# Forget gate ahead of the short convolution, another order of branch products, another order of modulation tiles

## What was changed

Three edits. The head takes the tiles of `w_ada` in the order 0, 2, 1, 3, so that shift and scale of the first four chunks are made before those of the last four, each half with its own bank, additions and scaling. The class that holds a merge gets an order of its products; the first merge takes two pairs of branch 0, then the same two pairs of branch 1, and so on, while the other merges keep their order. In the second layer the forget gate is written before the convolution.

```diff
 # the merges: the loop over (pair, branch) becomes a loop over m.order
+        self.order = order or [(p, b) for p in range(DC // 2) for b in range(len(branches))]
...
-    for p in range(DC // 2):
-        for b, br in enumerate(m.branches):
-            i = p * len(m.branches) + b
+    for i, (p, b) in enumerate(m.order):
+        br = m.branches[b]
...
 # first layer
-    ], k.ins["w_out"][0])
+    ], k.ins["w_out"][0], order=[(p + q, b) for p in (0, 2) for b in range(2) for q in range(2)])
...
 # head
+MOD_ORDER = (0, 2, 1, 3)
...
-            for u in range(MOD_TILES):
+            for u in MOD_ORDER:
                 sp.dma_start(k.slot(u, TILE), columns(k.ins["w_ada"], 0, TILE)(u)).then_inc(k.w_landed[u], 16)
...
-            for u in range(MOD_TILES):
+            for at, u in enumerate(MOD_ORDER):
                 pe.wait_ge(k.w_landed[u], 16)
                 modulation_products(k, cw, k.slot(u, TILE), u).then_inc(k.tile_done[u], 1)
-                if u:
-                    turn_rows(u - 1)
-                if u == 2:
-                    turn_x()
-            turn_rows(MOD_TILES - 1).then_inc(k.products, 1)
+                if at == 1:
+                    turn_rows(0)
+                if at == 2:
+                    turn_rows(1).then_inc(k.products, 1)
+                    turn_x()
+            turn_rows(2)
+            turn_rows(3).then_inc(k.products, 1)
...
-            for u in range(0, MOD_TILES, 2):
+            for u in MOD_ORDER[0::2]:
                 act.wait_ge(k.tile_done[u], 2)
                 nc.scalar.copy(rows[:, u * TILE:(u + 1) * TILE], k.ps[:, u, :]).then_inc(k.activations, 1)
-            act.wait_ge(k.vectors, MOD)
             for c in (2, 3, 6, 7):
                 act.wait_ge(k.products, X_TURNED + c // 2 + 1)
+                act.wait_ge(k.vectors, MOD[c // 4])
                 nc.scalar.activation(k.hT[:, c, :], chunk(c), ACT.Identity, bias=shift(c), scale=scale(c))
...
-            for u in range(1, MOD_TILES, 2):
+            for half in range(2):
+                u = MOD_ORDER[2 * half + 1]
                 dve.wait_ge(k.tile_done[u], 2)
                 nc.vector.tensor_copy(rows[:, u * TILE:(u + 1) * TILE], k.ps[:, u, :]).then_inc(k.vectors, 1)
-            dve.wait_ge(k.products, ROWS_TURNED)
+                dve.wait_ge(k.products, ROWS_TURNED[half])
...
-            for c in (0, 1, 4, 5):
-                dve.wait_ge(k.products, X_TURNED + c // 2 + 1)
-                nc.vector.tensor_scalar(k.hT[:, c, :], chunk(c), scale(c), shift(c), ALU.mult, ALU.add)
+                dve.wait_ge(k.vectors, MOD[half])
+                for c in (4 * half, 4 * half + 1):
+                    dve.wait_ge(k.products, X_TURNED + c // 2 + 1)
+                    nc.vector.tensor_scalar(k.hT[:, c, :], chunk(c), scale(c), shift(c), ALU.mult, ALU.add)
...
 # second layer, VectorE
         softplus_vector(k, dve, lam, s.lru_mag).then_inc(k.vectors, 1)
+        dve.wait_ge(k.activations, SOFTPLUS)
+
+        nc.vector.scalar_tensor_tensor(out=s.f, in0=s.f, scalar=0.0, in1=s.mag, op0=ALU.min, op1=ALU.subtract).then_inc(k.vectors, 1)
         wait_copied(k, dve, parts[0])
         convolve(k, dve, 0, 2, lambda tap, c: k.col("conv_lru_w_2", tap * 2 + c), s.xa)
         dve.sem_inc(k.vectors, 1)
-        dve.wait_ge(k.activations, SOFTPLUS)
-
-        nc.vector.scalar_tensor_tensor(out=s.f, in0=s.f, scalar=0.0, in1=s.mag, op0=ALU.min, op1=ALU.subtract).then_inc(k.vectors, 1)
```

More of the change, by code:

```diff
@@ L460, with __init__ @@
     STEPS = {"branch_read": 12, "branch_done": 10, "merged": 4, "out_done": 3, "stats_ready": 2, "added": 4, "normed": 2, "turned": 4, "hT_act": 2, "hT_dve": 2}
-    def __init__(self, k, name, branches, w_out, slots=(0, 1, 2, 3, 4), earlier=None):
+    def __init__(self, k, name, branches, w_out, slots=(0, 1, 2, 3, 4), earlier=None, order=None):
+        self.order = order or [(p, b) for p in range(DC // 2) for b in range(len(branches))]
         self.branches, self.loads, self.out = branches, [], []
@@ L482, in __init__, with ends_tile @@
         self.turned, self.hT_act, self.hT_dve = (m.turned, m.hT_act, m.hT_dve) if m else [k.sem(f"{name}_{what}") for what in ("turned", "hT_act", "hT_dve")]
+    def ends_tile(self, p, b):
+        return p == DC // 2 - 1 and "landed" not in self.branches[b]
     def wait_out(self, k, engine, t, h):
@@ L495, in branch_products @@
     nc = k.nc
-    for p in range(DC // 2):
-        for b, br in enumerate(m.branches):
-            i = p * len(m.branches) + b
[L499 to L512, removed]
-            else:
-                last.then_inc(k.tile_done[br["slot"]], 1)
+    for i, (p, b) in enumerate(m.order):
+        br = m.branches[b]
+        if p == 0:
+            if "landed" in br:
+                pe.wait_ge(br["landed"], 16)
+            else:
+                pe.wait_ge(k.w_landed[br["slot"]], 16 * (br["before"] + 1))
+        if i >= 4:
+            pe.wait_ge(m.branch_read, m.before["branch_read"] + i - 3)
+        w = br["weights"]
+        for n in range(2):
+            for c in range(br["chunks"]):
+                last = nc.tensor.matmul(k.ps[:, i % 4, n * S:(n + 1) * S], w[:, c, (2 * p + n) * P:(2 * p + n + 1) * P], br["rows"](c),
+                                        start=c == 0, stop=c == br["chunks"] - 1)
+        if m.ends_tile(p, b):
+            last.then_inc(k.tile_done[br["slot"]], 1)
+        else:
+            last.then_inc(m.branch_done, 1)
@@ L517, in merge_branches @@
 def merge_branches(k, dve, m):
     nc = k.nc
-    for p in range(DC // 2):
+    done = 0
+    for i, (p, b) in enumerate(m.order):
+        br = m.branches[b]
         pair = slice(2 * p, 2 * p + 2)
[L522 to L541, removed]
@@ new lines, in merge_branches @@
+        if m.ends_tile(p, b):
+            dve.wait_ge(k.tile_done[br["slot"]], br["before"] + 2)
+        else:
+            done += 1
+            dve.wait_ge(m.branch_done, m.before["branch_done"] + done)
+        sums = k.ps[:, i % 4, :].rearrange("p (c s) -> p c s", s=S)
+        gate = br["gate"][:, pair, :]
+        if b == 0:
+            nc.vector.tensor_tensor(m.mixed[:, pair, :], sums, gate, ALU.mult).then_inc(m.branch_read, 1)
+            continue
+        nc.vector.tensor_tensor(gate, sums, gate, ALU.mult).then_inc(m.branch_read, 1)
@@ L544, in output_product @@
+        dve.wait_ge(m.branch_read, m.before["branch_read"] + i + 1)
+        add = nc.vector.tensor_tensor(m.mixed[:, pair, :], m.mixed[:, pair, :], gate, ALU.add)
+        if b < len(m.branches) - 1:
+            k.vchain(add)
+        else:
+            add.then_inc(m.merged, 1)
 def output_product(k, pe, m, t, h, c):
@@ L1000, in head, with both @@
     p0, v0, a0 = k.starts()
-    COLS_TURNED, X_TURNED, ROWS_TURNED = p0 + 1, p0 + 1, p0 + DC // 2 + 2
-    COLS, NORMED, ROWS_ODD, MOD = v0 + 1, v0 + 1 + TT, v0 + 1 + TT, v0 + 1 + TT + MOD_TILES // 2 + 1
-    CONDITION, STATS, ROWS_EVEN = a0 + 1, a0 + 2, a0 + 2
+    COLS_TURNED, X_TURNED, ROWS_TURNED = p0 + 1, p0 + 2, (p0 + 2, p0 + 2 + DC // 2 + 1)
+    COLS, NORMED, MOD = v0 + 1, v0 + 1 + TT, (v0 + 1 + TT + 2, v0 + 1 + TT + 4)
+    CONDITION, STATS = a0 + 1, a0 + 2
+    ROWS_COPIED = (a0 + 3, v0 + 1 + TT + 1, a0 + 4, v0 + 1 + TT + 3)
+    half_bank = (6, 2)
+    def both(ap, half):
+        return ap.rearrange("p (g n) -> p g n", g=2)[:, :, 4 * half:4 * half + 4]
     def chunk(c):
@@ L1034, in _, with turn_rows @@
             pe.wait_ge(k.activations, CONDITION)
[L1036 to L1040, removed]
+            def turn_rows(at):
+                u, half = MOD_ORDER[at], at // 2
+                pe.wait_ge(k.vectors if at % 2 else k.activations, ROWS_COPIED[at])
                 for n in range(TILE // P):
-                    at = u * TILE + n * P
-                    last = nc.tensor.matmul(k.ps[:, 6, at // P:at // P + 1], rows[:, at:at + P], k.const("four_idents")[:, 0:1], start=True, stop=True)
+                    col = u * TILE + n * P
+                    last = nc.tensor.matmul(k.ps[:, half_bank[half], col // P:col // P + 1], rows[:, col:col + P], k.const("four_idents")[:, 0:1], start=True, stop=True)
                 return last
@@ L1093, in _ @@
                 nc.vector.tensor_scalar(k.xn[:, t, :], k.x[:, t, :], rstd[:, t:t + 1], None, ALU.mult).then_inc(k.vectors, 1)
-            for u in range(1, MOD_TILES, 2):
+            for half in range(2):
+                u = MOD_ORDER[2 * half + 1]
                 dve.wait_ge(k.tile_done[u], 2)
                 nc.vector.tensor_copy(rows[:, u * TILE:(u + 1) * TILE], k.ps[:, u, :]).then_inc(k.vectors, 1)
-            dve.wait_ge(k.products, ROWS_TURNED)
-            group, row, n, _, _ = PARAM_ROWS["b_ada"]
@@ L1109, in head @@
-    k.advance(pools=1, products=DC // 2 + 2, vectors=2 + TT + MOD_TILES // 2, activations=2 + MOD_TILES // 2)
+                dve.wait_ge(k.products, ROWS_TURNED[half])
+                group, row, n, _, _ = PARAM_ROWS["b_ada"]
```

(13 more changed lines are left out.)

## The program it belongs to

```python
# 1. at the start of the first layer
shift, scale, gate = jnp.split(jax.nn.silu(c) @ w_ada + b_ada, 3, axis=-1)
h = rms_norm(x, g_pre) * (1 + scale[:, None, :]) + shift[:, None, :]
...            # h @ w_in, then the two branches o_dn and o_mb
# 2. at the end of the first layer
y_dn = o_dn.reshape(b, s, DN_WIDTH) @ w_proj_dn
y_mb = o_mb @ w_proj_mb
gate_dn, gate_mb = jnp.split(jax.nn.sigmoid(merge_logit), N_BRANCH, axis=-1)
mixed = (gate_dn * y_dn + gate_mb * y_mb) @ w_out
# 3. in the second layer: a short causal convolution feeds the recurrent unit,
#    and the forget gate goes into running sums
logf = jax.nn.log_sigmoid(f_pre.astype(jnp.float32))
b = jnp.cumsum(fc, axis=-1)
```

## The kernel as it stood

| what | value |
|---|---|
| median of 3 runs | 2109.75 us (2108.01 to 2113.6) |
| the profiled execution, its own time | 2114.21 us |
| its span in the trace | 2112.4 us |
| busy in the span: TensorE matmul, VectorE, ScalarE | 1759.1, 414.1, 285.8 us |
| mean granted TensorE clock (1 is full speed) | 0.92 |
| chain that ended last, expert weight loads (down, up) | 19% and 18% of the span |
| first projection after the head begins | at 37.26 us |
| last merge (third layer) begins | at 1129.85 us |

### One profiled run, no edit

The page is one execution under the profiler, slowest core; times in us unless marked ns, Lnnn a source line. Parts: engine busy times, 40 slices in busy tenths (PEclk is TensorE's granted clock), DMA queues, the critical chain, the costliest instruction groups (busy, mean ns, idle before and its releaser), DMA issues. The chain is left out here.

```text
span 2112.4 us, 26172 instructions
## 1 busy us (share of the span) xinstructions
PE 1759.1 (83%) x11516; PEld 1077.1 (51%) x11516; DVE 414.1 (20%) x765; ACT 285.8 (14%) x465; POOL 6.0 (0%) x8
## 2 busy tenths in 40 slices
PE   6999999999999999999899986766666677666665
PEld 4867876788588747878688431222122122211211
DVE  0424421332100001536543300000000000000000
ACT  1240303342100002221131100000000000000001
POOL 0000000000000000000000000000000000000000
PEclk9999999999999999999999998888888878888888
DMA  8631370343564323320526899999999999999997
GB/s 306 213 135 41 120 279 3 120 160 140 179 218 150 118 90 101 103 78 4 168 80 246 336 429 427 429 428 428 429 429 428 428 429 428 428 429 428 428 429 329
DMA packets 120007, 558.41 MB, mean 264 GB/s; under 512 B 15544, under 2 KB 50429, under 8 KB 95229
## 3 DMA queue, kind: packets, MB, share of 16 engines
q1 hardware_dynamic: 117193, 547.71, 64.9%
q10 hardware_dynamic: 2740, 9.59, 1.2%
HBM read 556.22 MB, written 1.05 MB: 264 GB/s over the span
## 5 line engine op out<-in xcount | busy, mean ns | idle before, releaser
L3290 PE MATMUL ps<-ring,xn 128*32 128x512 f32 x2016 | 309.9, 745 | 177.3 <-DMA ring<-in_w_exp_up 115.0
L3290 PEld LDWEIGHTS ps<-ring,xn 128*32 128x32 f32 x2016 | 60.3, 123 | 370.3 <-DMA ring<-in_w_exp_up 183.5
L3318 PE MATMUL ps<-ring,hT 128*32 128x512 f32 x992 | 160.2, 778 | 104.7 <-DMA ring<-in_w_exp_down 101.2
L363 PE MATMUL ps<-hT,ring 128*128 128x256 f32 x1072 | 240.6, 387 | 4.8 <-PEq L1014 2.8
L363 PEld LDWEIGHTS ps<-hT,ring 128*128 128x128 f32 x1072 | 207.4, 194 | 37.2 <-issue 8.0
L837 PE MATMUL ps<-hT,ring 128*128 128x256 f32 x768 | 179.0, 383 | 0.0
L2061 PE MATMUL ps<-hT,ring 128*128 128x256 f32 x704 | 154.1, 382 | 2.4 <-PEq L732 1.8
L837 PEld LDWEIGHTS ps<-hT,ring 128*128 128x128 f32 x768 | 141.2, 190 | 19.8 <-issue 1.7
L2061 PEld LDWEIGHTS ps<-hT,ring 128*128 128x128 f32 x704 | 134.7, 192 | 21.7 <-issue 3.2
L3318 PEld LDWEIGHTS ps<-ring,hT 128*32 128x32 f32 x992 | 31.4, 126 | 216.5 <-DMA ring<-in_w_exp_down 149.5
L3393 DVE TENSOR_TENSOR hT<-hT,ps 128x512 f32<-128x512 f32 x16 | 11.0, 688 | 569.5 <-PE ps L3290 569.5
(11 more groups left out here) (540 smaller groups left out, 1413.0 us busy)
## 6 DMA issues: line engine op xcount, KB each, us to landing
ring<-in_w_exp_up SPq DMA_DIRECT2D x63, 2048.0 KB, 26.8
ring<-in_w_exp_gate SPq DMA_DIRECT2D x63, 2048.0 KB, 25.9
ring<-in_w_exp_down SPq DMA_DIRECT2D x62, 2048.0 KB, 26.2
ring<-in_w_in SPq DMA_DIRECT2D x28, 2048.0 KB, 8.0
ring<-in_w_ffn_in SPq DMA_DIRECT2D x11, 2048.0 KB, 8.8
ring<-in_w_in SPq DMA_DIRECT2D x6, 1536.0 KB, 6.6
ring<-in_w_ada SPq DMA_DIRECT2D x4, 2048.0 KB, 18.4
ring<-in_w_out SPq DMA_DIRECT2D x4, 2048.0 KB, 13.4
```

Of the source, the lines that this page charges most:

```text
L363: last = nc.tensor.matmul(k.ps[:, 2 * slot + n // 2, (n % 2) * S:(n % 2 + 1) * S], wt[:, c, n * P:(n + 1) * P], src[:, c, 0:S], start=c == ...
L3290: last = nc.tensor.matmul(k.ps[32 * j:32 * j + 32, bank, :], xe[:, 2 * n + cc, :], slot(q, EFF, opening)[:, cc, j * TILE:(j + 1) * TILE], ...
L3318: last = nc.tensor.matmul(k.ps[32 * i:32 * i + 32, Y + h, :], act_t[:, i, j, :], slot(q, D, opening)[:, i, h * BANK:(h + 1) * BANK], start ...
```

## Expected

TensorE was taken to bound the kernel up to about 1,160 us, then the expert weights. 0.95 + 1.93 + 4.90 + 2.5 + 0.4 = 10.7 us, from 2109.75 to 2099.0 us, range 2095 to 2104.5 us.

## Measured

Change in run time: -0.36%.

| kernel | median | lowest to highest | runs |
|---|---|---|---|
| before | 2110.09 us | 2107.19 to 2118.22 | 20 |
| with the change | 2104.65 us | 2097.67 to 2108.91 | 20 |

The ratio is 0.9964, 95% interval [0.9952, 0.9976]: 7.6 us less (5.1 to 10.1). The ratio compares the means of the runs; the two medians lie 5.4 us apart. The measured median stands 0.15 us above the upper end of the forecast range (2104.5 us); the ratio applied to the 2109.75 us from which the forecast started gives 2102.2 us, which is inside. The profiled execution took 2100.51 us (span 2098.7 us). That is 4 us under its kernel's median, and the one of before was 4 us over its own, so the two spans are 13.7 us apart, and several of these microseconds do not belong to the change.

What follows compares the result with a forecast made beforehand.

Steps and rivals of the forecast that it cites:

- the clock behind the new head: Start of the projections after the head: a shorter gap was counted as 0.4 us of gain.
- The wait for the forget gate: Second layer: TensorE's 4.90 us idle until VectorE writes the gate go when the gate is written before the convolution.
- The clock behind that wait: Second layer's projections: without the idle time the clock probably stays at 2.4 GHz, up to 3.1 us, counted as 2.5.
- The first merge's wait for the second branch's weights: First merge: a second pair of the first branch goes in front, so the weights are there and 1.93 us goes.
- The head: Before the first projection: two scaling operations per engine, not four, save 0.95 us; a shorter gap saves 0.4 us.
- The path to the end: Whole run: TensorE time saved before about 1,160 us shifts the rest earlier one for one.
- The forecast way to no gain: Third projection tile or experts' first tiles: saved time returns as weight waits, leaving 2107 us; within 0.3% had chance 0.11.

## Looking back

### Why the prediction came close, and where it missed

The kernel became 7.6 us faster (ratio 0.9964 [0.9952, 0.9976]), where 10.7 us were forecast. The main cause is the forget gate: with that edit alone the kernel took 8.0 us less (ratio 0.9962 [0.9951, 0.9973]). The step of the forecast that missed is the clock behind the new head (tiles of `w_ada` in another order, columns scaled in two halves): 0.4 us of gain were counted, and in the profiled execution TensorE lost 4.3 us there, in a longer and a second stretch at 1.2 GHz (a granted clock of 0.50). That this loss comes in every execution with the new head is not shown.

**The wait for the forget gate, 4.90 us: right.** In the second layer TensorE had sat idle until VectorE was through a convolution that had nothing to do with what TensorE waited for. After the change the running sums start as the first tile ends.

**The clock behind that wait, up to 3.1 us, counted as 2.5: right in kind, too small; it measured 3.5 to 3.9 us.** In the trace of before, TensorE stood idle from about 369.7 us, the clock was at its lower level from about 372 us, and it stayed there until about 382 us, 7.4 us after the work had begun again at 374.6 us. The view of stretches of before (start and end, length, busy time of TensorE, its weight loads, VectorE, ScalarE and GpSimd, then the granted clock, where 0.50 is the lower level, the DMA share and GB/s):

```profile
370.00:372.00 2.00, 0.00 (x0) 0.00 (x0) 1.06 (x4) 0.87 (x2) 0.00 (x0) 0.95 0.51 116
372.00:374.00 2.00, 0.00 (x0) 0.00 (x0) 1.93 (x6) 0.00 (x0) 0.00 (x0) 0.50 1.04 403
...
380.00:382.00 2.00, 2.00 (x6) 1.61 (x5) 0.00 (x0) 0.00 (x0) 0.00 (x0) 0.50 0.00 0
382.00:384.00 2.00, 2.00 (x10) 1.71 (x9) 0.00 (x0) 0.00 (x0) 0.00 (x0) 0.99 0.00 0
```

With the wait gone, the projection tile behind it (64 matmul records) took 14.06 us in place of 17.07, and the six matmuls of the running sums ahead of it about 0.6 us in place of 1.3. From the end of the first tile to the row behind the second it was 14.3 us, against 23.1 us before: 8.8 us. In two other kernels that kept the wait, that tile took 16.63 and 16.69 us, so there the gate is worth 8.4 us. The Trainium skill ("TensorE: Matmul & The Clock Gate", section "HAM oscillation — how this bites in real kernels") describes the pattern for waits for a DMA: the wait lets the clock of TensorE fall, and the work behind it starts at the lower one. The trace of before agrees for this wait for VectorE, with 3.0 us lost in one tile.

**The first merge's wait for the second branch's weights, 1.93 us: right.** The merge's products run without a gap, and from its start to the output product it takes 29.4 us, not 31.6, in the whole change and with that edit alone. In one kernel that kept the old order (only the head changed) the stretch took 33.4 us, since the clock fell behind the wait; there the edit would have been worth more. By the times alone (that edit alone: ratio 0.9999 [0.9988, 1.0011]) nothing could be said, since the runs of one kernel differ by over 10 us.

**The head, 0.95 us less scaling and 0.4 us of clock: the first right, the second of the wrong sign in the profiled execution.** The idle time ahead of the first projection fell from 2.82 to 1.96 us, 0.9 us. But the forecast took a shorter gap to mean less time at 1.2 GHz. In the profiled execution the opposite came. Lengths in us, from the start of the first projection; "small" are the 32 matmuls with eight columns:

| kernel | head | first tile | small | second tile | to the first merge |
|---|---|---|---|---|---|
| before | old | 15.74 | 3.63 | 14.06 | 235.65 us |
| forget gate alone | old | 15.74 | 3.63 | 14.06 | 235.65 us |
| merge order alone | old | 15.74 | 3.63 | 14.06 | 235.66 us |
| forget gate and merge order | old | 15.74 | 3.63 | 14.06 | 235.66 us |
| head alone | new | 16.61 | 4.67 | 16.36 | 239.86 us |
| whole change | new | 16.67 | 4.59 | 16.44 | 239.94 us |
| whole change, all columns scaled last | new | 15.53 | 3.63 | 15.75 | 237.14 us |
| whole change, small matmuls behind the second tile | new | 29.55 for both tiles | 3.63 | | 235.56 us |

Four traces with the old head agree to 0.01 us, though their first projections start anywhere from 35.69 to 38.67 us; the two traces with the new head as it stands in the change are 4.2 to 4.3 us longer. With the old head (forget gate alone) the last row turn (the one-column matmuls) ended at 32.87 us, the projections began at 35.69 us, and the clock was at its lower level from about 36.4 to 39.8 us. With the new one (whole change) the row turn ended at 33.14 us and the clock was low from about 33.6 to 40.4 us, so it fell already within the idle time and came back no sooner: 0.9 us more in the first tile. It then fell a second time, at about 54.1 us, behind 2.5 us of matmuls of eight columns, and stayed low until about 60.9 us: 1.0 us in those and 2.4 us in the next tile. Less the 0.9 us of the shorter gap, the head costs 3.4 us in these two traces. In the pair of profiled executions it seems to gain 2.2 us at the first projection. 1.3 us of that is the clock within the head, which differs from execution to execution: with the old head and the forget gate alone the first projection started at 35.69 us.

The two traces are nearly one and the same through the head (the last row turn ends at 33.14 us in both), so they count for little more than one. The last row of the table speaks against a fixed cost: that kernel runs the same instructions up to the small matmuls, with the same idle time of 1.96 us, but its clock was low for 3.4 us (34.3 to 37.7), as with the old head, and not for 6.8 us (33.6 to 40.4).

Added up from the traces: 8.4 to 8.8 us for the gate, 2.2 for the merge, less 3.4 for the head, is 7.2 to 7.6 us, and 7.6 were measured. So close a match is partly luck, as the interval of the measurement is 5.1 to 10.1 us. That the forecast came as near as 3 us has a part of luck too: it was 1.0 to 1.4 us too low on the clock behind the gate's wait and 0.3 us on the merge, which made up for some of the head's loss. Without the head it should be about 10.8 us; with the head put back the kernel took 11.6 us less than before (ratio 0.9945 [0.9929, 0.9961]). The head alone measured 1.9 us more, with an interval of 1.5 less to 5.1 more. The times alone do not prove the head's loss; the lengths in the two traces show it for those executions.

**The path to the end: right.** No DMA wait took the time over. The 8.9 us that the kernel is ahead in the fourth projection tile of the second layer are still there at the second merge. The further 4.9 us come nearly all from falls of the clock that happened in the one execution and not in the other: a group of 128 records ahead of the third merge took 29.56 us before and 27.87 after, eight matmuls ahead of the experts 6.31 and 4.74, the first 16 expert matmuls 3.62 and 1.92. Behind these the kernel after is 13.7 us ahead, and it stays so to the end of the span. The forecast way to no gain, waits for weights later on, did not come: the one small wait for weights in the gated layer's projection (0.57 us) went too.

**What stays open** is why the second fall comes with the new head, and in how many executions. With all the columns scaled only after both halves of shift and scale were made, so that the projections waited 2.88 us, about as before, the second fall was shorter but still there (237.1 us to the first merge). With the small matmuls moved behind the second tile it was absent in the one trace (235.6 us), but there the first stretch was shorter as well, ahead of the moved matmuls. So neither the earlier start, nor the place of the small matmuls, nor the tile order was shown to be the cause. The times do not tell either kernel from the whole change (9.9 and 9.3 us less than before, against 7.6).

### What to carry to other kernels

Before you price a wait of TensorE, read the length of the group behind it beside the same group elsewhere: here 4.9 us of waiting cost 8.4 to 8.8 us. Moving an independent operation of VectorE ahead of a long one that TensorE need not wait for was a cheap edit here, and it paid in full. When an edit shortens a gap of TensorE, do not count on less time at the lower clock: compare the lengths of identical groups behind the gap, in more than one trace of each kernel. An earlier start can be given back and more, and when the runs scatter by more than the effect, one trace shows what happened in one execution only.

### What was not expected of the hardware

The granted clock fell while TensorE was busy by its records: with the new head at about 54.1 us, in a row of 32 eight-column matmuls. It was back at about 60.9 us, after 6.8 us of work without a gap, while at the old head's first projection it was low for 3.4 us only. Behind the old head the same small matmuls left it at 1.00 in four traces. The stretches of the whole change:

```profile
53.00:54.00 1.00, 1.00 (x12) 1.00 (x11) 1.00 (x4) 0.00 (x0) 0.00 (x0) 1.00 1.04 383
54.00:55.00 1.00, 1.00 (x8) 1.00 (x7) 0.96 (x4) 0.00 (x0) 0.00 (x0) 0.53 1.04 341
...
60.00:61.00 1.00, 1.00 (x4) 0.79 (x3) 0.00 (x0) 0.00 (x0) 0.00 (x0) 0.56 0.52 197
```

An idle time of 1.93 us in the first merge of before did not lower it: the stretch around it is at 1.00. But with only the head changed, a wait of 2.03 us at the same place was followed by a fall from about 282.7 to 286.1 us, and the records behind it took 1.7 us longer. Idle times of nearly the same length had different outcomes here. The stretch of before:

```profile
272.00:282.00 10.00, 7.16 (x28) 5.29 (x29) 0.61 (x1) 1.99 (x3) 0.00 (x0) 1.00 0.93 348
```
